# Hybrid encoder layer on eight cores: mean squares taken over by TensorE, the rstd scaling by VectorE, and attention's value product four items behind

## The chip, the cores and the metric

One Trainium2 chip, all 8 cores. Each core computes one half of the sequence of one of the four batch entries. The metric is the device time of the slowest core in microseconds (us).

## The reference, cut to what matters

```python
def rms_norm(x, gain):                     # float32 inside
    return x * rsqrt(mean(x * x, -1) + 1e-6) * gain
hn = rms_norm(h, norm_pre)
u_s, z_s, q, k, v, z_n = split(hn @ w_in)                   # six projections, 512 wide
y_s = s5_bidirectional(u_s, ...)                            # 32 groups, 64-dim complex state, both directions
y_s = gelu(y_s); y_s = y_s * sigmoid(y_s @ w_glu + b_glu) * silu(z_s)
y_n = neighborhood_attention_2d(q, k, v, na_rpb) * silu(z_n)  # 8 heads of 64, window 8 x 16 clamped, learned bias
h = h + rms_norm(concat(y_s, y_n) @ w_out, norm_post)
h = h + sigmoid(h @ w_ple_gate) * rms_norm(p @ w_ple, ple_norm)
```

Shapes: batch 4, sequence 8192 (a grid of 128 x 64 tokens), width 1024, one layer.

## The kernel before, in words

Each core runs four blocks after each other; a barrier of all five engines stands between two blocks. Every engine has its own program, and waits on semaphores that the program writes out by hand; `settle` makes the engine itself wait for the operation it just issued. Activations lie with channels on partitions and 512 tokens along the free axis.

**block_u** makes the SSM input u for all 16 token tiles s (8 of the other half, 8 of its own) and the gate z for the odd ones. GpSimd's queue loads `xs[s]` (float32 in HBM, bf16 in SBUF) four tiles ahead, a load starting once TensorE has finished the tile in that buffer. For each tile ScalarE squares x (`squares`, two halves of 2048 columns, into `sq`). VectorE adds the eight 512-column blocks down to one (`adds(s)`: three instructions, L417 twice and L435), TensorE multiplies that by a matrix of 1/1024 (`mean(s)`, one matmul, L377), and ScalarE turns it into rstd (Ln, Exp with scale -0.5, L338 and L341) and copies it into `rsn` for later. TensorE projects x without the scaling (L406, 32 matmuls for u, 32 more for z), and VectorE scales by rstd while it moves the result out of PSUM (`evict`, L450, two halves each). The PSUM tiles of these halves rotate over three. `mean(s+1)` stands on TensorE behind the matmuls of tile s. Between evictions VectorE also prepares the state space matrices: `powers` (s = 1, 2), `coefs` (s = 4, 9), `bchunk` and `cchunk` (s = 5 to 8 and 10 to 13). SyncE's queue stores u, z and the matrices. At the end of s = 15 VectorE scales the k weights (L585, 8 instructions) and GpSimd multiplies the first x tile of the next block by rstd (L321, two instructions of 2048 columns).

**block_m** runs k = 0 to 16. In each, TensorE does eight projection units (k, v, q or the z_n gate; `unit`, L884 and L882), and for group pair k of the SSM the matrices B and C (L945, L955), the states (L900, L903), the matrices T (L967, L968) and, of k - 1, the outputs. VectorE writes MM (`matrices`, L1020), the angles, moves v and z_n units out of PSUM (L994, L1005), multiplies the states by a rotation (`twist`, L1057), takes the T matrices' first part (`lag0`, L1103), runs the scan (`scan`, L1071, four instructions, 256 and 128 columns), turns back (`untwist`) and makes the cosines. Even k hold q and z_n units, odd k hold k and v units. GpSimd multiplies the x tiles of this block by rstd (`normed`, L781): one call before every even k up to 14, two instructions of 2048 columns, as soon as TensorE has finished the last unit of the k before. In odd k GpSimd's queue also starts the load of an x tile or of a bias table.

**block_a** is the attention: 144 items n = (i, hp, s), 16 for each of nine row tiles i, four (a group m, one pair of heads) for each PSUM tile of outputs; items of i = 0 and i = 8 are half as wide or less. `scores(n)` on TensorE (L1329, two PSUM pairs in turn), exp on ScalarE into E (L1306, four buffers), times the exponentiated bias on VectorE in place (`prob`, L1382), then `weighted` on TensorE (L1353, L1356): values in one bank, the sum of weights in the other. On TensorE `scores(n)` is followed by `weighted(n-2)`. For each group m the sum's reciprocal comes either from VectorE (`reciprocals`, L1391, 16 of 36 groups) or from ScalarE as exp(-ln) (`logs`, L1285 and L1287, 20 of 36); GpSimd multiplies it by the gate z (L1273), and VectorE multiplies the values in PSUM by that and writes the bf16 mix, permuted (`gated`, L1398). `weighted` of group m waits for `gated(m-2)`. At n = 16 ScalarE exponentiates the last bias table tab8 (L1300), whose load GpSimd's queue starts at m = 3.

**block_t** is the output: not touched.

## Time and profile before

| | us |
|---|---|
| median of 3 runs (lowest, highest) | 1415.93 (1415.26, 1415.97) |
| time of the profiled execution | 1414.26 |
| span of its slowest core, core 5 | 1412.7 |
| TensorE busy | 1036.9 (73%) |
| VectorE busy | 1004.7 (71%) |
| ScalarE busy | 630.2 (45%) |
| GpSimd busy | 284.2 (20%) |

The span runs from the first to the last instruction of core 5; the other cores lie between 1398.0 and 1411.9 us. The execution's own time is 1.6 us over the span and 1.7 us under the median. In a row, PE is TensorE's matmuls, DVE VectorE, ACT ScalarE, POOL GpSimd; busy shares are averages over blocks with different limits, so each block is read by itself. The blocks meet near 298, 813 and 1066 us.

### The profile page before, as it was taken

The page shows a single profiled execution, that of the slowest core. Times are in us where ns is not written, and L with a number is a line of the kernel's source. Part 1 is how long each engine was busy: PE and PEld are TensorE (multiplying, and loading weights), DVE is VectorE, ACT ScalarE, POOL GpSimd, SP SyncE. Part 2 cuts the span into 40 slices and gives each one's busy share as a digit, 9 for nine tenths or more (in the row PEclk, how much of TensorE's full clock was granted, in tenths as well). Part 3 has the DMA queues.
Part 4 walks back from the last instruction along what each step waited for, and adds up shares of the span by engine and source line. Part 5 has one row for each costly group of instructions (what it writes and reads, how often), then busy time and mean ns, then how long its engine had stood idle before and what let it go on. Part 6 is the DMA issues. An engine that isn't in the chain of part 4 may idle for free. (4 is left out here: it accounts for less than half of the span.)

```text
span 1412.7 us, 21528 instructions; the slowest of 8 cores (1398.0 to 1412.7 us)
## 1 busy us (share of the span) xinstructions
PE 1036.9 (73%) x6624; PEld 512.1 (36%) x6624; DVE 1004.7 (71%) x1405; ACT 630.2 (45%) x975; POOL 284.2 (20%) x279
## 2 busy tenths in 40 slices
PE   2666768735679797797878544666754999999986
PEld 0222323313345353453545322333331444444442
DVE  1678889687576777777775225777773788888884
ACT  1453334202344343443534265656553656566542
POOL 2000000052020211202100001122120344554443
PEclk9788888978799998998999856777675999999998
DMA  9947877983233433343324464654205344443331
GB/s 182 179 75 149 167 148 142 202 147 79 67 105 118 120 88 87 104 143 94 96 83 133 142 201 113 178 154 128 72 27 137 108 134 141 140 132 122 117 108 60
DMA packets 87135, 173.91 MB, mean 123 GB/s; under 512 B 17776, under 2 KB 58864, under 8 KB 82672
## 3 DMA queue, kind: packets, MB, share of 16 engines
q1 hardware_dynamic: 80256, 128.10, 28.9%
q0 software_dynamic: 6768, 44.44, 19.5%
q8 instruction: 56, 0.92, 0.3%
q14 instruction: 55, 0.45, 0.1%
HBM read 153.76 MB, written 61.08 MB: 152 GB/s over the span
## 5 line engine op out<-in xcount | busy, mean ns | idle before, releaser
L1353 PE MATMUL ps<-sb_E,sb_Vb 128*64 128x256 bf16 (+4 forms) x1088 | 99.9, 311 | 74.8 <-DVE sb_E L1382 70.0
L1382 DVE TENSOR_TENSOR sb_E<-sb_E,sb_x 128x1024 bf16<-128x1024 bf16 (+3 forms) x128 | 83.7, 671 | 83.9 <-ACT sb_E L1306 83.4
L1306 ACT ACTIVATE sb_E<-ps 128x1024 bf16<-128x1024 f32 (+5 forms) x144 | 113.6, 811 | 57.2 <-PE ps L1329 56.3
L1629 PE MATMUL ps<-sb_wgate,sb_h1T 128*128 128x512 bf16 x512 | 118.1, 384 | 13.2 <-DVE sb_h1T L1650 11.4
L884 PE MATMUL ps<-sb_x,sb_wk 128*128 128x512 bf16 x288 | 86.9, 456 | 50.8 <-DVE sb_zg L1005 38.5
L406 PE MATMUL ps<-sb_x,sb_wu 128*128 128x512 bf16 x480 | 121.8, 418 | 0.0
L1353 PEld LDWEIGHTS ps<-sb_E,sb_Vb 128*64 128x64 bf16 x1088 | 59.7, 135 | 112.2 <-issue 109.3
L1071 DVE TENSOR_TENSOR_SCAN sb_R<-sb_rho,sb_wr 128x256 f32<-128x256 f32 x64 | 94.3, 1474 | 6.6
L1524 POOL TENSOR_TENSOR sb_et<-sb_et,sb_h 128x1024 f32<-128x1024 f32 x32 | 91.1, 2848 | 11.8 <-DVE sb_et L1639 11.8
L1329 PE MATMUL ps<-sb_Qb,sb_Kb 64*128 64x256 bf16 (+3 forms) x544 | 60.1, 305 | 44.2 <-DMA sb_Kb<-k_d 24.8
L1273 POOL TENSOR_TENSOR sb_rd<-sb_rd,sb_Zb 128x512 f32<-128x512 f32 (+1 forms) x36 | 41.9, 1165 | 222.7 <-DVE sb_rd L1391 146.7
L1629 PEld LDWEIGHTS ps<-sb_wgate,sb_h1T 128*128 128x128 bf16 x512 | 48.5, 99 | 82.1 <-issue 30.1
L406 PEld LDWEIGHTS ps<-sb_x,sb_wu 128*128 128x128 bf16 x480 | 50.9, 106 | 68.3 <-issue 21.2
L808 ACT ACTIVATE sb_Ks<-ps 128x512 bf16<-128x512 f32 x36 | 21.5, 598 | 109.3 <-PE ps L884 80.5
L882 PE MATMUL ps<-sb_wv,sb_x 128*128 128x512 bf16 x288 | 69.3, 385 | 0.0
L1589 PE MATMUL ps<-sb_wout,sb_mixn 128*128 128x512 bf16 x256 | 67.5, 387 | 2.2 <-DVEq L1663 2.2
L1589 PE MATMUL ps<-sb_wout,sb_x 128*128 128x512 bf16 x256 | 67.3, 386 | 0.0
L1566 ACT ACTIVATE sb_h1b<-sb_h 128x1024 bf16<-128x1024 f32 x32 | 33.9, 1058 | 72.9 <-DVE sb_h L1665 72.9
L884 PEld LDWEIGHTS ps<-sb_x,sb_wk 128*128 128x128 bf16 x288 | 31.4, 113 | 94.2 <-issue 75.3
L366 ACT ACTIVATE sb_sq<-sb_x 128x2048 bf16<-128x2048 bf16 x32 | 59.2, 1898 | 14.1 <-DMA sb_x<-xs 14.1
L781 POOL TENSOR_TENSOR sb_x<-sb_x,sb_rsn 128x2048 bf16<-128x2048 bf16 x16 | 65.1, 4092 | 0.2
L406 PE MATMUL ps<-sb_x,sb_wz 128*128 128x512 bf16 x256 | 58.6, 387 | 6.1 <-DVE sb_ust L450 6.1
(206 smaller groups left out, 2205.2 us busy)
## 6 DMA issues: line engine op xcount, KB each, us to landing
sb_xo<-xo SPq DMA_DIRECT2D x32, 512.0 KB, 4.1
out<-sb_et SPq DMA_DIRECT2D x32, 512.0 KB, 3.3
sb_x<-xs POOLq DMA_DIRECT2D x15, 1024.0 KB, 11.8
sb_x<-xn POOLq DMA_DIRECT2D x9, 1024.0 KB, 9.0
u_d<-sb_ust SPq DMA_DIRECT2D x128, 64.0 KB, 2.8
...
```

The lines of the kernel that those rows point to most:

```text
L406: ins = q.matmul(B.pair(k)[:, (ct % 2) * 512:(ct % 2) * 512 + 512], lhsT=w[:, kt, ct * 128:(ct + 1) * 128], rhs=x[:, kt, :], start=(kt == ...
L781: q.tensor_tensor(out=xs, in0=xs, in1=P.rsn[:, i + 1, :].unsqueeze(1).broadcast_to([128, 4, 512]), op=ALU.mult).then_inc(s_hn, 1)
L882: ins = q.matmul(B.f32(k), lhsT=x[:, kt, cs], rhs=wv[:, kt, :], start=(kt == 0), stop=(kt == 7))
L884: ins = q.matmul(B.f32(k), lhsT=W[nm][:, kt, cs], rhs=x[:, kt, :], start=(kt == 0), stop=(kt == 7))
L1071: e.settle(q.tensor_tensor_scan(out=R[:, ri, dst], data0=P.rho[:, d, k:k + 1].broadcast_to([128, n]), data1=wr[:, ri, src], initial=0.0, o ...
L1306: B.emptied(k, q.activation(out=E[n % 4][:, 0:2 * m].rearrange("p (h m) -> p h m", h=2), in_=B.pair(k).rearrange("p (h m) -> p h m", h=2)[ ...
L1329: ins = q.matmul(B.pair(k)[:, 512 * h + kb * nq:512 * h + kb * nq + nq], lhsT=Kb[(i + kb) % 3][rows, hp, 128 * s:128 * s + 128], rhs=rhs, ...
L1353: ins = q.matmul(ps[rows, o0:o0 + c7], lhsT=lhsT, rhs=E[n % 4][:, x0:x0 + c7], start=(n % 4 == 0 and kb == 0), stop=(n % 4 == 3 and kb == ...
L1382: q.tensor_tensor(out=ev, in0=ev, in1=tv, op=ALU.mult).then_inc(s_prob, 1)
L1524: q.tensor_tensor(out=et[u % 4][:], in0=et[u % 4][:], in1=h1[u % 3][:], op=ALU.add).then_inc(s["fin"], 1)
L1589: ins = q.matmul(B.pair(k)[:, 512 * h:512 * h + 512], lhsT=lhsT, rhs=X.wout[:, (kt + 4) % 8, 512 * h:512 * h + 512], start=(kt == 0), stop ...
L1629: ins = q.matmul(B.pair(k)[:, 512 * h:512 * h + 512], lhsT=h1T[(t - 1) % 2][:, kt, :], rhs=X.wgate[:, kt, 512 * h:512 * h + 512], start=(k ...
```

## The change

1. block_u: `adds` and its tile `ssum` are gone. `mean(s)` is now eight matmuls of 512 columns that sum the eight blocks of `sq` in PSUM, each half waiting for its half of the squares. `squares(s)` waits for `mean(s-2)`.
2. block_u: the k weights are scaled ahead of the evictions of s = 15 instead of behind them. `bchunk` stands between the two u evictions of its tile. The multiply of the first x tile by rstd goes from GpSimd to the end of VectorE's program.
3. block_m: `normed` goes from GpSimd to VectorE, in even k between `angles(k+1)` and unit 8k+4.
4. block_a: `weighted` runs four items behind, E has six buffers. Once a group is complete, VectorE multiplies the values in PSUM by the gate into a float32 SBUF tile `nz`; GpSimd multiplies `nz` by the reciprocal and writes the permuted bf16 mix. VectorE takes 9 reciprocals and ScalarE 27. `weighted` of group m waits for the gate multiply of m-2 and for the first reading of its sum. tab8 is exponentiated at n = 64.

```diff
@@ block_u, ScalarE and TensorE
-                e.wait_ge(s_ssum, s - 1)
+                B.wait_full(e, ("ms", s - 2))
 ...
-                e.wait_ge(s_ssum, s + 1)
                 B.wait_empty(e, k)
-                B.filled(k, q.matmul(B.f32(k), lhsT=ones[:], rhs=ssum[s % 2][:], start=True, stop=True))
+                for kt in range(8):
+                    if kt % 4 == 0:
+                        e.wait_ge(s_sq, 2 * s + 1 + kt // 4)
+                    ins = q.matmul(B.f32(k), lhsT=ones[:], rhs=sq[s % 2][:, kt, :], start=(kt == 0), stop=(kt == 7))
+                B.filled(k, ins)
@@ block_u, VectorE
             for s in range(16):
+                if s == 15:
+                    P.d_wk.wait(e, 0)
+                    for kt in range(8):
+                        q.tensor_scalar(out=P.wk[:, kt, :], in0=P.wk[:, kt, :], scalar1=P.npre[:, kt:kt + 1], scalar2=None,
+                                        op0=ALU.mult).then_inc(P.s_wk, 1)
                 evict("u", s, 0)
-                if s + 1 < 16:
-                    adds(s + 1)
+                if s in d_chunk:
+                    bchunk(d_chunk[s])
                 evict("u", s, 1)
 ...
+            e.wait_ge(s_halo, 16)
+            P.d_x[0].wait(e, 3)
+            for h in range(2):
+                xs = xb[0][:, 4 * h:4 * h + 4, :]
+                q.tensor_tensor(out=xs, in0=xs, in1=P.rsn[:, 0, :].unsqueeze(1).broadcast_to([128, 4, 512]),
+                                op=ALU.mult).then_inc(P.s_hn, 1)
@@ block_m, VectorE
                     if i == 3 and k + 1 < 16:
                         angles(k + 1)
+                    if i == 3 and k % 2 == 0 and k <= 14:
+                        normed(k // 2)
@@ block_a, which groups take VectorE's reciprocal
-            odd = [x for x in range(36) if x % 9 in (1, 3, 5, 7)]
+            odd = [x for x in range(36) if x % 4 == 2]
@@ block_a, GpSimd
-                q.tensor_tensor(out=r, in0=r, in1=z, op=ALU.mult).then_inc(s_rz, 1)
+                q.tensor_tensor(
+                    out=X.mixn[:, hp, :].rearrange("p (j c r) -> p j c r", j=8, c=8)[:, :, :, r0:r0 + nr],
+                    in0=nz[m % 2][:, 0:64 * nr].rearrange("p (c r j) -> p j c r", c=8, r=nr),
+                    in1=rd[m % 2][:, 0:64 * nr].rearrange("p (c r j) -> p j c r", c=8, r=nr), op=ALU.mult).then_inc(s_mix, 1)
@@ block_a, TensorE
-            for n in range(NI + 2):
+            for n in range(NI + LAG):
                 if n < NI:
                     scores(n)
-                if n >= 2:
-                    weighted(n - 2)
+                if n >= LAG:
+                    weighted(n - LAG)
@@ block_a, VectorE
+                q.tensor_tensor(out=o, in0=v, in1=z, op=ALU.mult).then_inc(s_nz, 1)
 ...
-                if n >= 6 and n % 4 == 2:
-                    reciprocals((n - 6) // 4)
-                if n >= 7 and n % 4 == 3:
-                    gated((n - 7) // 4)
+                if n >= LAG + 4 and n % 4 == 0:
+                    gated((n - LAG - 4) // 4)
+                    reciprocals((n - LAG - 4) // 4)
```

## Rows read from the trace of the kernel before

**Rows 1.** Windows, one per block (cut near): length, busy of PE PEld DVE ACT POOL.

```profile
0.00:298.00 298.00, 191.60 (x784) 80.95 (x784) 211.19 (x280) 98.34 (x91) 24.29 (x38) 0.87 0.81 154
298.00:813.00 515.00, 392.30 (x2528) 214.36 (x2528) 359.66 (x673) 196.29 (x405) 73.87 (x36) 0.90 0.39 106
813.00:1066.00 253.00, 146.73 (x1776) 77.73 (x1776) 165.11 (x196) 150.57 (x190) 45.19 (x43) 0.70 0.43 122
```

**Rows 2.** Groups of instructions on TensorE, block_u: busy, mean ns, idle before it.

```profile
L377 PE MATMUL ps<-sb_ssum,sb_ones 128*128 128x512 bf16 x16 | 7.7, 482 | 65.6 <-DVE sb_ssum L435 65.6
```

**Rows 3.** Waits of VectorE from 59 to 298 us: total, times, longest.

```profile
DVE sb_zst L450 <- PE ps L406: 10.5, 7, 2.3
DVE sb_ust L450 <- DMA u_d<-sb_ust: 6.0, 1, 6.0
```

**Rows 4.** Timeline of block_u, two tiles with their chunks: start, duration.

```profile
128.16 0.38 PE L377 MATMUL ps<-sb_ssum,sb_ones 128*128 128x512 bf16 x1
...
139.88 2.01 DVE L417 TENSOR_TENSOR sb_sq<-sb_sq 128x2048 bf16<-128x2048 bf16 x2
...
142.41 1.22 DVE L450 TENSOR_TENSOR sb_ust<-ps,sb_rso 128x1024 bf16<-128x1024 f32 x1
...
159.15 0.38 PE L377 MATMUL ps<-sb_ssum,sb_ones 128*128 128x512 bf16 x1
```

**Rows 5.** Windows, block_u from 120 us: the last three are clock, DMA share, GB/s.

```profile
120.00:286.00 166.00, 122.65 (x506) 52.33 (x506) 135.08 (x153) 52.20 (x48) 5.80 (x11) 0.88 0.83 159
```

**Rows 6.** Timeline, end of block_u and first matmul of block_m.

```profile
287.08 10.02 DVE L585 TENSOR_SCALAR sb_wk<-sb_wk,sb_npre 128x512 bf16<-128x512 bf16 x8
...
298.10 3.40 PE L884 MATMUL ps<-sb_x,sb_wk 128*128 128x512 bf16 x8 [12.27 <-PEq L588]
```

**Rows 7.** Timeline of block_m: the scans of k = 2, 4, 13, 15, GpSimd's multiply.

```profile
410.12 10.88 DVE L1071 TENSOR_TENSOR_SCAN sb_R<-sb_rho,sb_wr 128x256 f32<-128x256 f32 x4
...
467.69 10.89 DVE L1071 TENSOR_TENSOR_SCAN sb_R<-sb_rho,sb_wr 128x256 f32<-128x256 f32 x4
468.82 8.14 POOL L781 TENSOR_TENSOR sb_x<-sb_x,sb_rsn 128x2048 bf16<-128x2048 bf16 x2
...
730.61 2.54 DVE L1071 TENSOR_TENSOR_SCAN sb_R<-sb_rho,sb_wr 128x256 f32<-128x256 f32 x4
...
778.67 2.54 DVE L1071 TENSOR_TENSOR_SCAN sb_R<-sb_rho,sb_wr 128x256 f32<-128x256 f32 x4
```

**Rows 8.** Timeline of VectorE in k = 4, first operations behind the angles.

```profile
456.21 0.75 DVE L1005 SCALAR_TENSOR_TENSOR sb_zg<-sb_tz,ps 128x256 bf16<-128x256 bf16 x2 [2.21 <-ACT sb_tz L821]
458.15 2.54 DVE L1057 TENSOR_TENSOR sb_tt<-ps,sb_rt 128x384 f32<-128x384 f32 x4 [1.20 <-PE ps L903]
```

**Rows 9.** Timeline, start of block_m (k = 0 and 1).

```profile
306.10 3.88 DVE L1116 TENSOR_SCALAR sb_npre<-sb_npre 128x8 f32<-128x8 f32 x1
...
338.38 11.04 DVE L1071 TENSOR_TENSOR_SCAN sb_R<-sb_rho,sb_wr 128x256 f32<-128x256 f32 x4
...
363.68 0.60 ACT L808 ACTIVATE sb_Ks<-ps 128x512 bf16<-128x512 f32 x1 [28.82 <-DMA k_d<-sb_Ks]
```

**Rows 10.** Groups by form in block_a (L1353: all forms, from the page).

```profile
L1382 DVE TENSOR_TENSOR sb_E<-sb_E,sb_x 128x1024 bf16<-128x1024 bf16 x56 | 48.5, 880 | 26.3 <-ACT sb_E L1306 26.3
L1391 DVE RECIPROCAL sb_rd<-ps 128x512 f32<-128x512 f32 x12 | 40.2, 3350 | 0.0
...
L1398 DVE TENSOR_TENSOR sb_mixn<-ps,sb_rd 128x512 bf16<-128x512 f32 x28 | 30.0, 1073 | 13.3 <-POOL sb_rd L1273 13.3
...
L1273 POOL TENSOR_TENSOR sb_rd<-sb_rd,sb_Zb 128x512 f32<-128x512 f32 x28 | 36.5, 1303 | 148.0 <-DVE sb_rd L1391 113.2 <-ACT sb_rd L1287 34.7
...
L1353 PE MATMUL ps<-sb_E,sb_Vb 128*64 128x256 bf16 (+4 forms) x1088 | 99.9, 311 | 74.8 <-DVE sb_E L1382 70.0
...
L1285 ACT ACTIVATE sb_rd<-ps 128x512 f32<-128x512 f32 x16 | 9.5, 596 | 27.6 <-PE ps L1353 27.6
...
L1300 ACT ACTIVATE sb_tab<-sb_tab 128x3584 bf16<-128x3584 bf16 x1 | 3.2, 3191 | 10.0 <-DMA sb_tab<-tab 10.0
```

101 lines of the change are left out of this document (40 added, 61 removed).

## The prediction

> **What bounds the kernel now.** I read the windows by block first, since each block has its own limit [rows 1]. Of the three that change, block_u has VectorE busy 211 of 298 us against TensorE's 192, block_m has TensorE ahead (392 of 515) and block_a nobody (165, 151 and 147 of 253). A share alone says little, so next I read what TensorE waits for. In block_u its one matmul for the mean costs 0.48 us and is preceded by 65.6 us of idling, all of it for VectorE's sums [rows 2]. VectorE in turn waits for TensorE only 10.5 us after 59 us [rows 3]. So VectorE bounds block_u. In block_m the timeline shows one operation that has two lengths: the four scans take 10.9 us in k = 2 and 4, and 2.54 us in k = 13 and 15; in k = 4 GpSimd's rstd multiply runs from 468.8 to 477.0, inside the long scan [rows 7]. Two k with such a scan last 467.69 - 410.12 = 57.6 us, two without 778.67 - 730.61 = 48.1. In block_a the product on the values waits 70.0 us for VectorE's `prob`, VectorE waits 26.3 us before its wide `prob` for ScalarE's exp, and the mix waits 13.3 us for GpSimd [rows 10]: a ring of short waits, not a full engine.
>
> The sum is made against the profiled execution, 1414.26 us (span 1412.7 and 1.6 us around it); the median is 1.7 us above it.
>
> **block_u.** `adds` costs VectorE 142.41 - 139.88 = 2.53 us each, next operation included [rows 4]; 16 of them are 40.5 us. TensorE gets seven more matmuls per tile; at 191.6 us / 784 = 0.24 us each [rows 1] that is 27 us, hidden in the 65.6 us it idles [rows 2]. A pair of tiles with chunks lasts 159.15 - 128.16 = 31.0 us [rows 4] and would last 26 with VectorE still the limit; TensorE needs 96 projection and 16 mean matmuls for it, 112 x 0.24 = 27 at that mean (an upper bound, it holds cold stretches) and a little less when warm. Moving `bchunk` between two evictions issues nothing new; it lets TensorE run on while VectorE works. What takes from the 40.5: TensorE can be only three half tiles ahead, so behind the long `powers` and `coefs` it becomes the one awaited, which I put at 4 us (bounds: none, and the 10.5 us it is awaited now [rows 3]). And the transfers: from 120 to 286 us the DMA engines are 83% busy [rows 5], 138 us of 166; eleven `adds` (28 us) lie there, which leaves exactly 138. Queues that are never empty cost something: the last u eviction already waited 6.0 us for a store [rows 3]. I take 6 us more (bounds 0 and 15). At the end, 298.10 - 287.08 = 11.0 us pass between the start of the k weight multiplies and block_m [rows 6]; the eight take 10.0, since they sit out most of GpSimd's two multiplies there (L321, the same operation as the one of 8.1 us in [rows 7]). Without that I take 2.7 us for them (bounds 10.0 - 8.1 = 1.9 and 10.0), now ahead of s = 15, and VectorE multiplies x itself, two instructions of 2048 columns at twice the 1.22 us that 1024 take [rows 4] less one start, 2.3 us each: 4.5, and 1 for the barrier. Gain 11.0 - 5.5 - 2.7 = 2.8. Sum: 40.5 - 4 - 6 + 2.8 = **33 us** (20 to 41).
>
> **block_m.** Taking `normed` off GpSimd frees four things. At the start, an 8-column multiply took 3.88 us beside GpSimd's first call and should take 0.2, ahead of the matrices that TensorE needs first: 3.7. The scan of k = 0 took 11.04 [rows 9], 8.5 too long; behind it stand the states' transfer, then on SyncE's queue the load of k = 2 and the store of the k tile, for which ScalarE waits 28.8 us [rows 9] with TensorE behind it: 8.5. Six cycles k = 2 to 12 save 57.6 - 48.1 = 9.5 each, which includes the TensorE idle and the cold matmuls after it. Against this, VectorE gets 8 x 4.5 us. In an even k the place chosen has 2.21 us of idle before the first z_n unit and 1.20 before `twist` [rows 8]; 4.5 - 3.4 = 1.1 us stay, behind which queue the z_n unit, `twist`, `lag0` and so TensorE's T matmuls. In k = 0 and 2 VectorE is early anyway. Sum: 3.7 + 8.5 + 6 x (9.5 - 1.1) - 1.1 (k = 14) = **61.5 us** (48, if all 4.5 us are exposed in four of the cycles, to 68).
>
> The GpSimd queue also holds loads, and no multiply stands before them any more. The Trainium skill, page "SBUF — State Buffer", section "SBUF: two separate sides", says that a VectorE operation with two SBUF inputs and a GpSimd one that reads SBUF exclude each other for a whole instruction. By that rule the gate multiply (one PSUM input) and the reciprocals of block_a are never held, only `prob` is; the sum below counts that.
>
> **block_a.** VectorE's 165.1 us lose 5 long and 2 short reciprocals (5 x 3.35 + 2 x 1.75 = 20.3) and 36 permuted mixes (28 x 1.07 + 8 x 0.6 = 34.9) and gain 36 gate multiplies. Such a form, PSUM times bf16 into float32, is not in the trace; the bounds are half of the 1.22 us that 1024 columns from PSUM take [rows 4], 0.65, and the 1.07 of the permuted one. It is not permuted, so 0.65: 28 x 0.65 + 8 x 0.35 = 21. That leaves 131 us, old holds by GpSimd included. GpSimd's new multiply reads both inputs permuted in steps of 32 bytes. Nearest rows: 1.30 us for today's straight one, and that times 1.65 (VectorE's permuted 1.07 over 0.65), 2.15. I take 1.8, between; 28 x 1.8 + 8 x 0.9 = 58 us for all. How much of that holds `prob` is open: nothing beyond what is there now, or all 58; I take half, 29. VectorE: 160 us. ScalarE: 150.6 + 7 more groups x 2 passes x 0.60 = 159. TensorE: 147 at a mean clock of 0.70 [rows 1], not the limit even if it stays there. VectorE idles 88 us in this block now. The 26.3 and 13.3 us named above go, since a product four items behind finds its `prob` done, and so do tab8's 10.0 us [rows 10], whose load then has 48 items' time; some 3 us of waiting for the first values go too. 35 us stay: first loads, table exps, drain. 160 + 35 = 195 against 253: **58 us** (35 to 75).
>
> The Trainium skill, page "GPSIMD Engine Reference", section "Performance pitfalls for Q7 kernels", says that a read whose inner step exceeds 8 bytes costs about 2.9 cycles per element instead of 1.9. By it the new multiply would take 1.30 x 1.5 = 1.95 us, an estimate, and the sum would be worse by half of 36 x 0.15, 3 us; this speaks against the move to GpSimd but not loudly. No run here shows it yet.
>
> SyncE's queue: q and k tiles for i + 2 are issued once the last product of i is done, now 12 items before they are needed instead of 14, at 1.2 us an item. That is 15 us; I expect them to land in time, but it is the next thing to be late. block_t is the same.
>
> **Sum.** 33 + 61.5 + 58 = 152.5; 1414.3 - 152.5 = 1261.8, plus 1.7 for the median: **1263 us**.
>
> **Rivals.**
> 1. *block_a stays a ring.* GpSimd's multiply takes 2.15 us and holds `prob` every time, or VectorE's and ScalarE's 160 us don't overlap well. Holds of 28 x 2.15 + 8 x 1.1 = 69 us give VectorE 131 + 69 = 200 us; with 35 idle, 235 against 253: gain 18, time 1303. For it: today's idle is spread over many short waits. Against: two more E buffers and four items of distance.
> 2. *Transfers bound block_u.* If the 138 us stretch instead of shrink, only the adds before 120 us and the end help: gain about 33 - 20 = 13, time 1283. For it: 83% [rows 5] and the 6.0 us [rows 3]. Against: only one eviction in the block waits for a store at all, at its end.
> 3. *The long scans are not GpSimd's doing*, so the change doesn't do in block_m what it should. Then 61.5 goes and 8 x 4.5 = 36 is added: 1361. Against: 2.54 and 10.9 us for the same form, and 8.1 us between them is GpSimd's call.
> 4. *Slower:* GpSimd's permuted multiply in block_a is far off both rows and, with `prob` held and the outputs' PSUM and nz tiles waiting for it, becomes the bound. It eats the gain from 36 x (P - 1.8) = 152 on, P = 6.0 us; at 6.5 us the time is 1263 + 36 x 4.7 = 1432. Against: 2048 columns of such a multiply, four times as many, take 8.14 / 2 = 4.1 us [rows 7].
>
> **How the numbers follow.** The forecast 0.73, rivals 0.12, 0.11, 0.02 and 0.02. The forecast's own range: low with u 40, m 66 and a 70 (1240), high with u 25, m 52 and a 45 (1294); both ends at once are unlikely, and rivals 1 and 2 lie within or just past the high one. Range 1238 to 1300. A measurement of this kernel tells about 0.2% from no change, some 3 us. Faster 0.97, same 0.01, slower 0.02.
>
> **What would show it.** In block_u: no wait before the mean, pairs with chunks at 25 to 27 us, block_m's first matmul near 265. In block_m: every set of four scans at 2.55 us; two k in 49 to 50 us; two instructions of 2.3 us before the z_n unit; TensorE's wait for `lag0` in even k about 1 us longer. In block_a: items at about 1.25 us, no wait of the value product for `prob`, GpSimd's multiply near 1.8 us, some `prob` lengthened by it. The forecast is wrong if scans stay long, if VectorE shows idle time for stores in block_u, or if `prob` is held most of the time.

## The result and the profile after

The changed kernel takes 1326.28 us by the median of the first comparison (lowest 1308.62), against 1415.95 for the kernel before. Two of its four executions there fell into a slower state that the chip has, at a lower clock on one die; the undisturbed ones take 1308.6 to 1323.6 us, and the ratio of undisturbed ones is 0.9277 (95% interval 0.9217 to 0.9337). The profiled execution takes 1308.62 us, its slowest core (core 0) spans 1307.0, and the others 1287.9 to 1306.6. So between the spans of the two slowest cores (1412.7 and 1307.0) 105.7 us came where 152.5 were forecast, and the time lies above the range of 1238 to 1300, by the median and by the profiled execution. The windows by block, core 0 (length; busy time of PE, PEld, DVE, ACT, POOL; granted clock; DMA share; GB/s), answer to [rows 1]:

```profile
0.00:286.50 286.50, 208.93 (x896) 89.76 (x897) 171.67 (x234) 98.38 (x91) 16.21 (x36) 0.91 0.83 160
286.50:752.30 465.80, 386.19 (x2528) 212.17 (x2528) 331.95 (x689) 196.78 (x405) 8.28 (x20) 0.93 0.43 118
752.30:957.20 204.90, 133.10 (x1776) 72.09 (x1776) 170.42 (x189) 153.14 (x205) 76.21 (x44) 0.76 0.57 155
957.20:1307.00 349.80, 304.62 (x1536) 138.63 (x1536) 282.59 (x256) 184.96 (x289) 141.56 (x161) 0.96 0.39 119
```

These windows are cut to 0.1 us: block_m begins at its first matmul, block_a and block_t at ScalarE's first table load. Cut in the same way, the profiled core of before has 298.1, 515.0, 259.7 and 339.9. The gains are 11.6, 49.1, 54.9 and -9.9 us, forecast were 33, 61.5, 58 and 0: 21.4, 12.4, 3.1 and 9.9 us are missing, 46.8 in all. By the means of eight cores (the table below) they are 21.7, 45.0, 52.3 and -11.3: block_u ends anywhere from 270.6 to 286.5 us, and the slowest core is one with a late end.

**Block_u.** VectorE lost 39.5 us of work. The means of s = 6, 12 and 14 on TensorE, changed kernel:

```profile
127.65 1.89 PE L371 MATMUL ps<-sb_sq,sb_ones 128*128 128x512 bf16 x8
...
207.25 1.89 PE L371 MATMUL ps<-sb_sq,sb_ones 128*128 128x512 bf16 x8
...
231.84 1.89 PE L371 MATMUL ps<-sb_sq,sb_ones 128*128 128x512 bf16 x8
```

and that of s = 14 before, whose mean of s = 6 starts at 128.16 [rows 4]:

```profile
255.00 0.38 PE L377 MATMUL ps<-sb_ssum,sb_ones 128*128 128x512 bf16 x1
```

From s = 12 to 14 pass 24.6 us, a little under the 25 to 27 of the forecast. But the 11.6 us that block_u gained come from unlike parts. Up to the mean of s = 6 the two kernels are 0.5 us apart; from there to s = 14 it takes 104.2 us instead of 126.8, 22.6 less; and from s = 14 to block_m it takes 54.7 instead of 43.1, 11.6 more. Then the waits of VectorE from 59 us on (total, times, longest), which answer to [rows 3]:

```profile
DVE sb_Bst L412 <- DMA mats_d<-sb_Bst: 15.6, 2, 14.9
DVE sb_zst L436 <- PE ps L401: 12.0, 5, 3.2
DVE sb_ust L436 <- PE ps L401: 12.0, 5, 4.1
```

Before, VectorE waited for TensorE ahead of u evictions too, a line that [rows 3] do not show:

```profile
DVE sb_ust L450 <- PE ps L406: 3.2, 2, 1.8
```

So it is 24.0 us against 13.7 for TensorE, and 15.6 against 6.0 for stores. The DMA engines are not evenly full; a window in the middle of the block (DMA share 0.96), in which nothing is late yet:

```profile
150.00:200.00 50.00, 45.77 (x208) 20.23 (x206) 42.20 (x59) 22.29 (x20) 2.12 (x4) 0.98 0.96 199
```

The timelines of SyncE's queue, VectorE and TensorE show the long one (start, duration, [idle before it and what ended it]):

```profile
222.58 23.06 SPq L271 DMA_DIRECT2D u_d<-sb_ust  x8
...
274.41 0.34 SPq L277 DMA_DIRECT2D zs_d<-sb_zst  x1
286.18 0.34 SPq L715 DMA_DIRECT2D sb_mt<-mats_d  x1
```

```profile
245.28 1.23 DVE L412 TENSOR_TENSOR sb_Bst<-sb_m 128x1024 bf16<-128x1024 f32 x1 [14.93 <-DMA mats_d<-sb_Bst]
...
274.25 4.49 DVE L575 TENSOR_TENSOR sb_x<-sb_x,sb_rsn 128x2048 bf16<-128x2048 bf16 x2
286.89 2.62 DVE L1099 MEMSET sb_Vs<- 128x3072 bf16 x1 [8.15 <-PEq L578]
```

```profile
248.38 9.09 PE L401 MATMUL ps<-sb_x,sb_wu 128*128 128x512 bf16 x32 [14.65 <-DVE sb_ust L436]
...
286.50 3.57 PE L863 MATMUL ps<-sb_x,sb_wk 128*128 128x512 bf16 x8 [13.49 <-PEq L578]
```

Eight u stores take SyncE 23 us to issue, where the eight before them took 5.3, and two matrix stores issued at 215.68 and 217.41 land at 245.19 and 246.21; `bchunk`, which now stands in front of a u eviction, waits for a matrix store, and TensorE with it, whose next 32 matmuls then take 9.09 us instead of 7.07. At the end SyncE issues the last z store at 274.41 and goes on at 286.18, when it has landed. VectorE's multiply of x, 4.49 us as forecast, is done at 278.74 and waits for that: what ends block_u is a store, not the engines. GpSimd had started the load of a whole x tile of block_m 0.8 us before that store, and both land at 285 us.

**Block_m.** All sets of four scans take 2.55 us but one, 2.90. Timelines of VectorE and TensorE in k = 8, an even k:

```profile
565.61 2.55 DVE L1058 TENSOR_TENSOR_SCAN sb_R<-sb_rho,sb_wr 128x256 f32<-128x256 f32 x4
...
576.84 4.48 DVE L996 TENSOR_TENSOR sb_x<-sb_x,sb_rsn 128x2048 bf16<-128x2048 bf16 x2
...
593.48 2.55 DVE L1058 TENSOR_TENSOR_SCAN sb_R<-sb_rho,sb_wr 128x256 f32<-128x256 f32 x4
```

```profile
560.42 0.22 PE L946 MATMUL ps<-sb_Cs,sb_mt 128*128 128x128 bf16 x1 [1.34 <-DVE sb_tm L1090]
...
561.63 1.89 PE L861 MATMUL ps<-sb_wv,sb_x 128*128 128x512 bf16 x8
...
585.69 0.22 PE L946 MATMUL ps<-sb_Cs,sb_mt 128*128 128x128 bf16 x1 [2.58 <-DVE sb_tm L1090]
...
586.91 3.51 PE L863 MATMUL ps<-sb_x,sb_wn 128*128 128x512 bf16 x8
```

The first two stand in an odd k, the last two behind `normed`. TensorE waits 1.24 us longer, about as forecast, but then eight matmuls take 3.51 us instead of 1.89: the granted clock is at the lower of its two levels for them. Two k take 51.0 us instead of the 49 to 50 of the forecast and the 57.6 of [rows 7].

**Block_a.** Groups by form, which answer to [rows 10] (busy, mean ns | idle before it):

```profile
L1374 DVE TENSOR_TENSOR sb_E<-sb_E,sb_x 128x1024 bf16<-128x1024 bf16 x56 | 85.1, 1555 | 0.2
...
L1398 DVE TENSOR_TENSOR sb_nz<-ps,sb_Zb 128x512 f32<-128x512 f32 x28 | 19.0, 679 | 0.0
```

```profile
L1260 POOL TENSOR_TENSOR sb_mixn<-sb_nz,sb_rd 128x512 bf16<-128x512 f32 x28 | 63.4, 2264 | 85.3 <-DVE sb_nz L1398 45.8 <-DVE sb_rd L1383 39.5
```

The gate multiply costs what was forecast (0.68 against 0.65 us) and the idle time before `prob` is gone. But the wide `prob` became 0.68 us longer than in [rows 10], and GpSimd's multiply takes 2.26 us, not 1.8. One of them in the timelines of VectorE and GpSimd:

```profile
840.18 0.68 DVE L1398 TENSOR_TENSOR sb_nz<-ps,sb_Zb 128x512 f32<-128x512 f32 x1
840.78 3.13 DVE L1374 TENSOR_TENSOR sb_E<-sb_E,sb_x 128x1024 bf16<-128x1024 bf16 x2
```

```profile
841.08 2.28 POOL L1260 TENSOR_TENSOR sb_mixn<-sb_nz,sb_rd 128x512 bf16<-128x512 f32 x1 [1.76 <-DVE sb_nz L1398]
```

The end of the gate multiply releases GpSimd. The first `prob` of the two behind it has just begun and takes 0.68 us; the second begins 0.3 us behind GpSimd's multiply and takes 2.53 us, until 0.55 us past its end. On core 0 each of the 28 multiplies of 512 columns holds a `prob` in this way; 28 of the 56 wide ones are long.

**Block_t**, whose code is the same, is 10 us longer. VectorE's add of xo, before (L1665) and after (L1661):

```profile
L1665 DVE TENSOR_TENSOR sb_h<-sb_h,sb_xo 128x1024 f32<-128x1024 f32 x32 | 53.1, 1660 | 6.9 <-DVE sb_h L1660 6.9
```

```profile
L1661 DVE TENSOR_TENSOR sb_h<-sb_h,sb_xo 128x1024 f32<-128x1024 f32 x32 | 75.1, 2347 | 6.5 <-DVE sb_h L1656 6.5
```

In the kernel before this add takes 1.23 us in the tiles 0 to 22 and 2.6 to 3.0 in 23 to 31; after, it is long in 9 to 20 too, and a tile takes about 10.35 us there instead of 9.4. The timelines of VectorE and GpSimd over tiles 8 and 9 show the turn:

```profile
1057.23 1.23 DVE L1661 TENSOR_TENSOR sb_h<-sb_h,sb_xo 128x1024 f32<-128x1024 f32 x1 [0.20 <-DVE sb_h L1656]
...
1066.97 3.38 DVE L1661 TENSOR_TENSOR sb_h<-sb_h,sb_xo 128x1024 f32<-128x1024 f32 x1 [0.20 <-DVE sb_h L1656]
```

```profile
1047.63 0.55 POOL L1516 TENSOR_TENSOR sb_rr<-sb_rr,sb_nhalf 128x1 f32<-128x1 f32 x1
...
1057.35 1.51 POOL L1516 TENSOR_TENSOR sb_rr<-sb_rr,sb_nhalf 128x1 f32<-128x1 f32 x1 [0.45 <-POOL sb_rr L1514]
1058.83 2.36 POOL L1520 TENSOR_TENSOR sb_et<-sb_et,sb_h 128x1024 f32<-128x1024 f32 x1
...
1066.92 2.35 POOL L1520 TENSOR_TENSOR sb_et<-sb_et,sb_h 128x1024 f32<-128x1024 f32 x1
```

One `pow` of GpSimd starts 0.3 us late, falls behind the start of VectorE's add instead of ahead of it and lasts until 0.4 us past its end. VectorE's next operation waits for it, and from the next tile on GpSimd's add begins 0.05 us ahead of VectorE's and holds it for its whole length.

### The profile page after: what moved, and what is told of

The parts are those of the page before. It is cut to its first block and busy times, and to the rows that moved or that the text cites. A ratio compares the mean times of both kernels' runs of the same rounds, so it can differ in the third digit from the quotient of the medians.

```text
span 1307.0 us, 21728 instructions; the slowest of 8 cores (1287.9 to 1307.0 us)
## 1 busy us (share of the span) xinstructions
PE 1032.8 (79%) x6736; PEld 512.6 (39%) x6736; DVE 956.6 (73%) x1368; ACT 633.3 (48%) x989; POOL 242.3 (19%) x261
## 5 line engine op out<-in xcount | busy, mean ns | idle before, releaser
L1374 DVE TENSOR_TENSOR sb_E<-sb_E,sb_x 128x1024 bf16<-128x1024 bf16 (+3 forms) x128 | 118.8, 977 | 39.3 <-ACT sb_E L1296 39.0
L401 PE MATMUL ps<-sb_x,sb_wu 128*128 128x512 bf16 x480 | 109.3, 386 | 19.4 <-DVE sb_ust L436 19.4
L1345 PE MATMUL ps<-sb_E,sb_Vb 128*64 128x256 bf16 (+4 forms) x1088 | 90.8, 291 | 31.6 <-DVE sb_rd L1383 18.0
L1260 POOL TENSOR_TENSOR sb_mixn<-sb_nz,sb_rd 128x512 bf16<-128x512 f32 (+1 forms) x36 | 72.7, 2020 | 136.5 <-DVE sb_nz L1398 90.6
L863 PE MATMUL ps<-sb_x,sb_wk 128*128 128x512 bf16 x288 | 74.8, 407 | 13.5 <-PEq L578 13.5
L1562 ACT ACTIVATE sb_h1b<-sb_h 128x1024 bf16<-128x1024 f32 x32 | 33.9, 1059 | 104.2 <-DVE sb_h L1661 104.2
L1520 POOL TENSOR_TENSOR sb_et<-sb_et,sb_h 128x1024 f32<-128x1024 f32 x32 | 81.5, 2546 | 10.8 <-DVE sb_et L1635 10.8
L1661 DVE TENSOR_TENSOR sb_h<-sb_h,sb_xo 128x1024 f32<-128x1024 f32 x32 | 75.1, 2347 | 6.5 <-DVE sb_h L1656 6.5
L863 PE MATMUL ps<-sb_x,sb_wn 128*128 128x512 bf16 x256 | 69.7, 423 | 0.0
L830 ACT ACTIVATE sb_Ts<-ps 128x384 bf16<-128x384 f32 x64 | 29.7, 491 | 70.5 <-PE ps L947 70.5
L863 PE MATMUL ps<-sb_x,sb_wq 128*128 128x512 bf16 x256 | 60.0, 379 | 0.0
## 6 DMA issues: line engine op xcount, KB each, us to landing
sb_Ub<-u_d SPq DMA_DIRECT2D x32, 256.0 KB, 4.7
```

Source lines behind the costliest of these rows:

```text
L401: ins = q.matmul(B.pair(k)[:, (ct % 2) * 512:(ct % 2) * 512 + 512], lhsT=w[:, kt, ct * 128:(ct + 1) * 128], rhs=x[:, kt, :], start=(kt == ...
L863: ins = q.matmul(B.f32(k), lhsT=W[nm][:, kt, cs], rhs=x[:, kt, :], start=(kt == 0), stop=(kt == 7))
L1260: q.tensor_tensor(out=X.mixn[:, hp, :].rearrange("p (j c r) -> p j c r", j=8, c=8)[:, :, :, r0:r0 + nr], in0=nz[m % 2][:, 0:64 * nr].rearr ...
L1345: ins = q.matmul(ps[rows, o0:o0 + c7], lhsT=lhsT, rhs=E[n % NE][:, x0:x0 + c7], start=(n % 4 == 0 and kb == 0), stop=(n % 4 == 3 and kb == ...
L1374: q.tensor_tensor(out=ev, in0=ev, in1=tv, op=ALU.mult).then_inc(s_prob, 1)
L1520: q.tensor_tensor(out=et[u % 4][:], in0=et[u % 4][:], in1=h1[u % 3][:], op=ALU.add).then_inc(s["fin"], 1)
```

## The experiments

Each changes the changed kernel in one respect (u_half_late in two, best1 in five); ratios are to the kernel before. The blocks are separated by barriers, so what an edit does is read from its block's length: the mean of the eight cores of the profiled execution, with lowest and highest.

| | block_u | block_m | block_a | block_t |
|---|---|---|---|---|
| before | 298.4 (295.7-301.8) | 511.5 | 256.0 | 339.2 |
| changed | 276.7 (270.6-286.5) | 466.5 | 203.7 (201.9-205.3) | 350.5 |
| u_b_behind | 277.6 (271.7-282.2) | 465.2 | 205.6 | 350.8 |
| u_half_x | 270.0 (265.9-274.5) | 465.7 | 204.5 | 350.8 |
| u_late_xn | 268.0 (260.0-277.6) | 475.0 | 204.5 | 350.6 |
| u_half_late | 260.2 (257.5-263.0) | 466.6 | 205.1 | 339.1 |
| m_gp | 276.0 | 510.1 (509.0-511.4) | 203.8 | 340.1 |
| m_split | 275.6 | 456.4 (454.5-459.2) | 204.8 | 351.1 |
| a_no_mul | 274.7 | 465.8 | 188.9 (184.0-194.7) | 339.7 |
| a_straight | 276.1 | 465.9 | 195.6 (192.4-202.1) | 349.9 |
| a_mul_dve | 278.3 | 466.2 | 198.2 (195.0-201.8) | 339.8 |
| t_order | 275.4 | 466.1 | 204.3 | 337.5 (335.7-338.0) |
| t_pad | 275.8 | 466.3 | 204.3 | 339.7 (337.7-341.5) |
| best1 | 270.1 (262.8-277.8) | 457.0 | 200.0 | 337.6 |

Block_u falls into three parts, cut at the means of s = 6 and s = 14 (mean of the eight cores of the same executions, lowest and highest where they differ much):

| | start to s = 6 | s = 6 to 14 | s = 14 to block_m |
|---|---|---|---|
| before | 128.1 | 126.7 | 43.6 (43.0-44.6) |
| changed | 125.4 | 105.1 (104.2-107.4) | 46.3 (42.2-54.7) |
| u_b_behind | 123.9 | 111.2 (111.0-111.6) | 42.5 (40.2-45.2) |
| u_half_x | 124.7 | 104.8 | 40.5 (38.6-44.9) |
| u_late_xn | 125.6 | 105.4 | 37.0 (31.2-46.2) |
| u_half_late | 124.8 | 104.7 | 30.8 (30.7-31.3) |
| best1 | 124.7 | 113.8 (111.0-121.5) | 31.7 (30.7-32.8) |

### Block_u: the place of the wait, or the transfers

```diff
-                if s in d_chunk:
-                    bchunk(d_chunk[s])
                 evict("u", s, 1)
 ...
                 if s in d_chunk:
+                    bchunk(d_chunk[s])
                     cchunk(d_chunk[s])
```

> The changed kernel with bchunk back behind the evictions of its tile, nothing else. In the changed kernel block_m's first matmul starts at 286.5 us on core 0 and 285.2 on core 3, where VectorE waits 15.6 and 14.5 us for a store of the matrices in front of a u eviction, and at 270.6 to 279.1 on the other six. Theory 1 (the place is what costs: bchunk's wait for its store stands in front of an eviction that TensorE needs): no core waits so, block_u ends at 268 to 273 us on all eight, and the kernel takes 1308.6 - 14 = about 1295 us. Theory 2 (the transfers are what is short, and the place only decides who shows it): the waits come back at another store, that of u, VectorE waits 12 us or more for stores on every core, and block_u ends no earlier than 271 us on the best core and at 280 or later on the worst; time 1303 to 1310. The rest of the kernel takes what it took.

Measured: ratio 0.9237 (0.9219 to 0.9255), 1308.2 us. No core waits for a matrix store any more, every core waits 7.8 to 9.6 us for a u store, and block_u is no shorter (277.6 against 276.7). The place decides who shows the wait, not that there is one; it evens out the cores (the slowest ends at 282.2 instead of 286.5). Against theory 2, though, the waiting is 8 to 10 us and not 12. The place is not worth nothing, either: by the table of parts, `bchunk` behind the evictions costs 6.1 us from s = 6 to 14 and gives 3.8 back behind s = 14. So standing between the evictions it did what the change wanted of it, and the stores took that.

```diff
-    P.d_x[L % NX].start(q.dma_start(out=xb[L % NX][:], in_=xsrc(L)))
+    P.d_x[L % NX].start(q.dma_start(out=xb[L % NX][:, 0:4, :], in_=xsrc(L)[:, 0:4, :]))
```

> The changed kernel with the loads of the x tiles 4 to 15 of block_u cut to their first four blocks of eight. What it leaves out: half of these tiles, whose upper half keeps older data; every instruction of the engines stays. Block_u ends at 270.6 to 286.5 us in the changed kernel, and VectorE waits 6 to 16 us for stores on each core; with bchunk behind the evictions it waits 7.8 to 9.6 us for one u store on each core and ends at 271.7 to 282.2. Theory 1 (bytes in flight are short: the stores wait behind the x loads, which are half of the DMA time): with 12 MB less to read the waits for stores vanish on all cores (below 2 us), block_u ends at 255 to 262 us, and the kernel takes about 1290 us. Theory 2 (the stores wait for themselves: eight issues of 64 small packets for each tile on one queue): VectorE still waits 6 us or more for stores on most cores and block_u ends at 268 or later.

Measured: 1300.73 us, ratio 0.9199 (0.9172 to 0.9225). Between the two: 6.7 us shorter, but 6.5 to 11 us of waiting for one store stay on every core. On core 0 they end at 235 us and on the cores 1, 3 and 4 at 249 to 255, where the loads in flight are the k weights and block_m's tiles, which this edit leaves whole. All that is gained lies behind s = 14 (40.5 us instead of 46.3); from s = 6 to 14, where the DMA engines of the changed kernel are up to 96% busy, half the bytes of x change nothing (104.8 against 105.1).

```diff
-                else:
+                elif L < 18:
                     P.d_x[L % NX].start(q.dma_start(out=xb[L % NX][:], in_=dr["xn"][L - 16]))
@@ block_m, GpSimd, behind the load of wn
+            for L in (18, 19):
+                P.d_x[L % NX].start(q.dma_start(out=xb[L % NX][:], in_=dr["xn"][L - 16]))
```

> The changed kernel with the loads of the third and fourth tile of block_m moved from the end of block_u to GpSimd's program in block_m, behind the weights; nothing is left out. The last z store of block_u is issued at 274.4 us on core 0 and block_m starts at 286.5, when it has landed. Theory 1 (loads that block_u does not need are in the way of the stores that end it): the last store lands in 6 to 8 us instead of 12, block_u ends 5 us earlier on the mean of the cores (264 to 281), block_m is not longer by more than 1 us since these tiles are needed 80 and 130 us into it, and the time is about 1304. Theory 2 (a store of 512 KB takes its 12 us anyway): the end of block_u and the time stay within 2 us.

Measured: 1308.47 us, ratio 0.9253 (0.9234 to 0.9271). SyncE's queue and VectorE at the end of block_u, core 0:

```profile
256.26 0.34 SPq L277 DMA_DIRECT2D zs_d<-sb_zst  x1
260.76 0.34 SPq L715 DMA_DIRECT2D sb_mt<-mats_d  x1
```

```profile
261.47 2.62 DVE L1101 MEMSET sb_Vs<- 128x3072 bf16 x1 [1.00 <-PEq L578]
```

SyncE goes on 4.5 us after it issued the last store instead of 11.8, and the barrier now costs VectorE 1.0 us, not 8.15. Block_u is 8.7 us shorter on the mean, and block_m 8.5 longer: its first u tile shares the engines with the same two loads, and TensorE waits 7.6 us for it on core 0. The expectation that block_m would not pay was wrong; nothing was gained, only moved.

```diff
@@ u_half_x, and in block_m, GpSimd:
             for k in range(18):
+                if k == 0:
+                    B.wait_full(e, ("p", 3))
+                    for L in (18, 19):
+                        P.d_x[L % NX].start(q.dma_start(out=xb[L % NX][:], in_=dr["xn"][L - 16]))
```

> The changed kernel with the x tiles 4 to 15 of block_u loaded by half (the upper half keeps older data, which is what it leaves out) and the third and fourth tile of block_m loaded behind block_m's first k units instead of in block_u. With the halves alone block_u ended at 265.9 to 274.5 us and VectorE still waited 6.5 to 11 us for a store, at 240 us, where the loads in flight are not the halved ones but the k weights and four whole tiles of block_m; with the two tiles late (and at the very start of block_m) it ended at 260.0 to 277.6, and block_m took 9 us more, 7.6 of them TensorE's wait for its u tile. Theory 1 (bytes: what VectorE waits for at the end of block_u are stores that share the DMA engines with loads of 2 MB each): the waits for stores fall below 3 us on every core, block_u ends at 252 to 259 us, and block_m, whose two tiles now load behind its first u tile, takes 466 to 469. Theory 2 (the stores' own queue): 6 us or more of waiting for stores stay on most cores and block_u ends at 262 or later.

Measured: 1282.46 us, ratio 0.9029 (0.8973 to 0.9085). The waits for stores are 2.6 to 5.5 us, block_u ends at 260.2 us, on all cores within 5.5 us, and block_m pays nothing. Theory 1's limits for the waits (3 us) and for the end of block_u (259) are missed by 2.5 and 4 us on the worst core, but transfers explain 16.5 us of block_u, all but one of them behind s = 14 (30.8 us instead of 46.3). Block_u is 38 us shorter than before. That does not show that the 33 of the forecast were there for the engines' work alone: the kernel before was not run with fewer bytes, and its own end waits for a store too.

### Block_m: whose doing the scans are, and what normed costs on VectorE

```diff
@@ block_m: normed from VectorE's i == 3 back to the end of GpSimd's loop
+                if k % 2 == 0 and k <= 14:
+                    normed(e, q, k // 2)
```

> The changed kernel with normed of block_m back on GpSimd, as in the kernel before; nothing else. Theory 1 (GpSimd's two long multiplies hold the scans): the four scans of k = 0, 2, 4 and so on take about 10.9 us together again and 2.55 in odd k, two k take 57 to 58 us instead of 51.0, and block_m 505 to 512 us instead of 466: of the 49 us that the change brought there, 3.7 at the start and what block_u's end leaves it are not this. Theory 2 (the scans were long because of something else that the change removed, as the multiplies at the end of block_u): they stay at 2.55 us and block_m at 460 to 470. Time by theory 1 about 1352.

Measured: 1339.14 us, ratio 0.9439 (0.9381 to 0.9497). Block_m is back at 510.1 us. VectorE and GpSimd in one even k, core 3 (three of the four scans in one row):

```profile
452.65 10.10 DVE L1061 TENSOR_TENSOR_SCAN sb_R<-sb_rho,sb_wr 128x128 f32<-128x128 f32 x3
...
484.15 2.55 DVE L1061 TENSOR_TENSOR_SCAN sb_R<-sb_rho,sb_wr 128x256 f32<-128x256 f32 x4
```

```profile
452.99 8.14 POOL L771 TENSOR_TENSOR sb_x<-sb_x,sb_rsn 128x2048 bf16<-128x2048 bf16 x2
```

So 43.6 of the mean's 45.0 us in block_m hang on this one move, and the third rival of the prediction is out.

```diff
                     if i == 3 and k % 2 == 0 and k <= 14:
-                        normed(k // 2)
+                        normed(k // 2, 0)
 ...
                     lag0(k, 3)
+                if k % 2 == 0 and k <= 14:
+                    normed(k // 2, 1)
                 unit(8 * k + 6)
```

> The changed kernel with the two halves of normed apart: the first stays behind the angles, the second goes behind the last lag0, in front of the n unit 8k+6, where VectorE waits 1.70 us for ScalarE in an even k. In the changed kernel an even k takes 27.9 us and an odd one 23.05; TensorE waits 2.58 us for lag0 in k = 8 where an odd k has 1.34, and the eight matmuls behind it take 3.51 us instead of 1.89. Theory 1 (4.5 us in one piece make TensorE wait long enough that its clock drops, and the slow matmuls are the larger part of what normed costs): with 2.3 us in each place the wait falls to about 1.3 us, no matmul behind it is slow, an even k takes 25 to 26 us, and block_m loses 7 x 2.4 = 17 us (12 to 20): time about 1292. Theory 2 (VectorE has no room for it at either place: it is the sum of 4.5 us that is exposed): an even k stays within 0.7 us of 27.9 and block_m within 5 us of 465.9.

Measured: 1296.74 us, ratio 0.9166 (0.9149 to 0.9183). Block_m is 10.1 us shorter, between the theories; two k take about 49.5 us instead of 51.0. TensorE's n units from 380 to 690 us on core 1, in the changed kernel and here:

```profile
L863 PE MATMUL ps<-sb_x,sb_wn 128*128 128x512 bf16 x192 | 54.2, 433 | 0.0
```

```profile
L863 PE MATMUL ps<-sb_x,sb_wn 128*128 128x512 bf16 x192 | 45.3, 379 | 0.0
```

These matmuls are all at the higher level now; some v units of the next k (399 instead of 379 ns) are not, and TensorE's wait for `lag0` falls from 40.7 to 32.1 us. Theory 1 has the mechanism, but only half of `normed`'s cost comes back (1.5 of 51.0 - 48.1 = 2.9 us for two k), in part because some slow matmuls only moved by a k.

### Block_a: what GpSimd's multiply costs VectorE

```diff
+            for hp in range(4):
+                e.settle(q.memset(X.mixn[:, hp, :], 0.0))
 ...
-                    out=X.mixn[:, hp, :].rearrange("p (j c r) -> p j c r", j=8, c=8)[:, :, :, r0:r0 + nr],
 ...
+                q.tensor_tensor(out=X.mixn[:, hp, 64 * r0:64 * r0 + 8], in0=nz[m % 2][:, 0:8], in1=rd[m % 2][:, 0:8],
```

> The changed kernel with GpSimd's multiply of block_a cut from 512 (256) columns to 8, all waits kept; mixn is zeroed at the start of the block instead. What it leaves out: the product of gated values and reciprocals, except 8 columns. In the changed kernel VectorE's prob of 1024 columns takes 1.56 us on the mean (56 of them), 0.68 where it is not held by my guess from the form of 768 (0.55), and GpSimd's multiply 2.26 us of 512 columns. Theory 1 (each multiply holds the prob behind the gate for nearly its whole length): the prob of 1024 columns falls to 0.7 us or little above, VectorE's busy time in block_a from 170 to 120 us, and the block, then bound by ScalarE's 153 us and its own start and end, takes 175 to 190 us instead of 204.8. Theory 2 (the long prob is VectorE's own affair, GpSimd only runs beside it): it stays above 1.3 us and the block within 5 us of 204.8.

Measured: 1281.51 us, ratio 0.9062 (0.9025 to 0.9099). The wide `prob`, core 3:

```profile
L1374 DVE TENSOR_TENSOR sb_E<-sb_E,sb_x 128x1024 bf16<-128x1024 bf16 x56 | 37.4, 679 | 3.9 <-ACT sb_E L1296 3.0
```

From 1555 to 679 ns, 56 times: 49 us of VectorE were waiting for GpSimd. VectorE's busy time in the block falls as much, from 170.4 to 121. Block_a falls by only 14.8, since ScalarE (153 us busy) is next: VectorE now idles 27.1 us before the narrower `prob`, 26.5 of them for its exp.

```diff
-                    out=X.mixn[:, hp, :].rearrange("p (j c r) -> p j c r", j=8, c=8)[:, :, :, r0:r0 + nr],
-                    in0=nz[m % 2][:, 0:64 * nr].rearrange("p (c r j) -> p j c r", c=8, r=nr),
 ...
+                q.tensor_tensor(out=X.mixn[:, hp, 64 * r0:64 * (r0 + nr)], in0=nz[m % 2][:, 0:64 * nr],
+                                in1=rd[m % 2][:, 0:64 * nr], op=ALU.mult).then_inc(s_mix, 1)
```

> The changed kernel with GpSimd's multiply of block_a reading and writing its columns in order instead of permuted. What it leaves out: the order of mixn. The permuted multiply takes 2.26 us of 512 columns (1.17 of 256), block_a of the kernel before had an unpermuted one at 1.30. Theory 1 (the permutation is what the multiply costs over 1.30, and VectorE is held for as long as the multiply runs): it takes 1.25 to 1.4 us, the prob of 1024 columns falls from 1.56 to about 1.1 us (the hold halves), and block_a takes 192 to 198 us. Theory 2 (two float32 inputs and a bf16 output cost that much in any order): above 1.8 us, and block_a within 4 us of 204. In block_t nothing was changed; it may take 339 or 350 us.

Measured: 1300.67 us, ratio 0.9168 (0.9109 to 0.9227). GpSimd's multiply, core 0:

```profile
L1260 POOL TENSOR_TENSOR sb_mixn<-sb_nz,sb_rd 128x512 bf16<-128x512 f32 x28 | 41.9, 1496 | 98.0 <-DVE sb_nz L1396 57.3 <-DVE sb_rd L1381 40.7
```

1.50 us, a little over the range of theory 1, the wide `prob` 1138 ns, block_a 195.6 us: both follow the multiply's length. The permutation costs 2264 / 1496 = 1.51 times. The Trainium skill, page "GPSIMD Engine Reference", section "Performance pitfalls for Q7 kernels", has 2.9 against 1.9 cycles for steps over 8 bytes, 1.53 times; the runs agree.

```diff
@@ GpSimd's multiply goes to VectorE, two items behind the gate
+                if n >= LAG + 6 and n % 4 == 2:
+                    mixed((n - LAG - 6) // 4)
```

> The changed kernel with block_a's last multiply (nz by the reciprocal, permuted) on VectorE, two items behind the gate multiply, and GpSimd left with its loads. In the changed kernel GpSimd's 36 multiplies take 72.7 us and the prob of 1024 columns behind each is held: 1.56 us on the mean against 0.68 with the multiply cut away, 49 us in all, and block_a takes 204.8 us against 188 (184.0 to 194.7) with it cut away. Theory 1 (a multiply costs VectorE more by holding it than by being done there): VectorE does it in 1.07 us as it did the permuted mix before (0.6 for half size), 35 us in all against 50 of holding, VectorE's busy time falls from 170 to about 156 us and the block to 193 to 200 us; time about 1300. Block_t then starts in another rhythm of GpSimd and VectorE and may take 339 or 350 us, whatever block_a does. Theory 2 (VectorE was not what bounds block_a, or the multiply waits there for ScalarE's reciprocals and holds up the prob behind it): block_a takes 205 us or more.

Measured: 1291.27 us, ratio 0.9116 (0.9085 to 0.9146). The same multiply on VectorE, core 0:

```profile
L1399 DVE TENSOR_TENSOR sb_mixn<-sb_nz,sb_rd 128x512 bf16<-128x512 f32 x28 | 30.4, 1085 | 0.0
```

VectorE's busy time in the block falls from 170.4 to 149.8 us although it does 35 us more, and block_a by 5.5. Theory 1's price of the multiply (1.07 us), its length of the block (193 to 200) and its direction hold; the busy time fell further than the 156 us that it said.

### Block_t: who comes first

```diff
                     e.wait_ge(s["et"], u + 1)
+                    if t < 32:
+                        e.wait_ge(s["h1"], 2 * t + 2)
```

> The changed kernel with one more wait in block_t: GpSimd's final add of tile t-2 waits until VectorE's add of xo for tile t is done. Block_t takes 349.8 us in the changed kernel and 339.9 before, with the same code. VectorE's add takes 1.23 us in the first 9 tiles of the one and the first 23 of the other and 2.6 to 3.4 us afterwards, and the period of a tile goes from 9.4 to about 10.3 us with it. Theory 1 (who comes first holds the other for the whole operation: where GpSimd's add begins a few tenths ahead of VectorE's, VectorE stands until it is done): with the order fixed VectorE's add takes 1.23 us in all 32 tiles, GpSimd's is held somewhat in its place, the period is 9.4 us, block_t takes 333 to 338 us, the kernel about 1296. Theory 2 (the longer period has another cause, and the long add is only where it shows): the period stays 10.3 us, the idle time moves to VectorE's wait for the final add (it is three tiles behind), and block_t takes 348 us or more.

Measured: 1300.53 us, ratio 0.9179 (0.9151 to 0.9208). VectorE, core 3:

```profile
L1677 DVE SCALAR_TENSOR_TENSOR sb_x<-sb_tzs,sb_x 128x512 bf16<-128x512 bf16 x32 | 45.6, 1426 | 21.1 <-ACT sb_tzs L1549 15.1 <-DVE sb_et L1668 6.1
...
L1663 DVE TENSOR_TENSOR sb_h<-sb_h,sb_xo 128x1024 f32<-128x1024 f32 x32 | 39.2, 1226 | 6.5 <-DVE sb_h L1658 6.5
```

The add is short in all 32 tiles, block_t 13 us shorter. GpSimd's add still costs something: it now holds the small L1677, 1.43 us against 0.86.

```diff
+            for _ in range(5):
-            e.settle(q.memset(nhalf[:], -0.5))
+                e.settle(q.memset(nhalf[:], -0.5))
```

> The changed kernel with four more memsets of one column on GpSimd at the start of block_t, where it idles; nothing else. In the changed kernel block_t's tiles 0 to 8 have the short period (9.4 us) and tile 9 to 20 the long one, on all eight cores; with block_a's multiply cut and four memsets put in block_a, the long one comes only at tile 23, as in the kernel before. Ahead of the change of rhythm one pow of GpSimd starts 0.3 us late (0.45 us of idle before it instead of 0.15), comes behind VectorE's add instead of ahead of it and is held 1.5 us instead of 0.55. Theory 1 (the late start belongs to a place in GpSimd's stream of instructions, so a few more instructions move it): the rhythm changes at another tile, the same one on all cores, and block_t takes 338 to 347 us. Theory 2 (it comes from the state in which block_a leaves the engines or from a transfer): tile 9 again, 350 us.

Measured: 1297.38 us, ratio 0.9175 (0.915 to 0.92). The rhythm turns at tile 23 instead of 9 on all eight cores, and block_t takes 339.7: four useless instructions are worth 11 us. The other runs say the same without being made for it: those that give GpSimd more or fewer instructions ahead of block_t (a_no_mul, a_mul_dve, m_gp, u_half_late) have 339 to 340 us, and those that give it as many (u_b_behind, u_half_x, u_late_xn, m_split, a_straight) 350 to 351. Why GpSimd starts late at that place is open: the runs show that it moves with the number of instructions ahead of it, and nothing of what causes it.

### All five together

> The changed kernel with the five edits together that the runs so far speak for: bchunk behind its tile's evictions, two tiles of block_m loaded behind its first k units, normed in two halves, block_a's last multiply on VectorE, and GpSimd's final add of block_t behind VectorE's. By the sum of what each gave alone: block_u 261 to 270 us on the slowest core (one store wait of 6 to 8 us stays), block_m 457, block_a 198, block_t 338: 1257 to 1265 us, ratio to the kernel before 0.89. If block_u's losses come back in block_m, or the edits disturb each other, it is above 1272.

Measured: 1270.14 us, ratio to the kernel before 0.8948 (0.8911 to 0.8986). Faster than both kernels (two loads placed as in u_half_late, whole tiles), but 5 us over the upper end of what was expected. By the table of parts the end of block_u is as short as in u_half_late (31.7 us), and what is missing lies from s = 6 to 14: 111 us at the least, as in u_b_behind, because `bchunk` stands behind the evictions here, where 105 would be had with it between them. No run has whole tiles, the late loads of u_half_late and `bchunk` between the evictions, so whether that is better in sum is open. The profiled execution takes 1282.4 us, 12 over the median: in it cores 0 and 1 take 121 us for that part, at a granted clock of 0.80 from 120 to 240 us where core 4 has 0.99. Why their clock is lower is open, and it says nothing of the median.

## Why the prediction was wrong, step by step

**Block_u's terms.** The price of `adds` was right (40.5 us; VectorE's busy time fell by 39.5). The step that failed is to count all sixteen of them as time saved, less 4 us for TensorE, 6 for stores and plus 2.8 at the end. In the profiled cores the first part, to the mean of s = 6, has 13.0 us less work for VectorE and is 0.5 us shorter. In the first 60 us VectorE waits for the u weights (30.1 us, 27.1 before), for TensorE (8.4, 5.8) and for rstd; behind that, where `powers` stand, it is TensorE again that it waits for, 11.6 against 3.6. The forecast named this wait behind `powers` and `coefs` and put 4 us to it; its row of 10.5 us left out the 3.2 ahead of the u evictions. All waits for TensorE after 59 us rose by 24.0 - 13.7 = 10.3. From s = 6 to 14 the forecast held: eight `adds` are 20.2 us, and 22.6 came. Behind s = 14 it had 2.8 and the last `adds`, 2.5, as gains, and 11.6 were lost.

*The transfers*, 6 us, were 9.6 (15.6 us of waiting for stores against 6.0) plus 2.0 of slow matmuls behind them. *The end*, +2.8: the k weights took 2.2 us and the x multiply 4.5, both as forecast, but from the multiply's start to block_m pass 12.25 us and not 5.5, because SyncE waits for the last store. Before, that store landed at 296.1, 1.0 us ahead of the end of the weight multiplies at 287.08 + 10.02 = 297.1 [rows 6], so it was not seen.

What was wrong in the thinking is where the DMA engines hurt. The forecast spread "83% busy" over the block. The stretch at 96% kept its pace; what cost time were stores that share the engines with whole tiles loaded for block_m, at 222 to 246 us and at the end, and u_half_x, u_late_xn and u_half_late gain only there. The cost was also looked for at the evictions' own store, while the moved `bchunk` carries a wait for another one in front of an eviction; u_b_behind shows that this decides which wait shows, and hardly the mean. Rival 2 named the transfers, but not so: by it the stretch from 120 us on would not shrink and the part before it would, and it is the other way round. That its gain of 13 lies near the 11.6 of the slowest core is luck; the mean of the cores gained 21.7.

**Block_m's terms.** That the long scans were GpSimd's holding was right (m_gp). The long scans' worth was right in size, 57.6 to 48.1 us for two k without them; `normed`'s exposure was not: 2.9 us for each pair of k, not 1.1, because TensorE's longer wait of 1.2 us was priced and the slow matmuls behind it were not (m_split). From k = 2 to 13 the gain is 320.5 - 278.6 = 41.9 us against 6 x 8.4 = 50.4; from the block's start to k = 2 it is 9.2 against 12.2; from k = 13 to 15 it is -2.9 against -1.1; behind k = 15 it is +0.9. The sum is 49.1. Between k = 2 and 12 the step that failed is the exposure of `normed`, 1.1 for 2.9; that only 9.2 of 12.2 us came at the start is not traced to one of its terms.

**Block_a's terms.** The total (55 against 58) hides errors that cancel. VectorE's own work was put at 131 us, with old holds in it. It is 121 us in a_no_mul, and 149.8 less the 35.3 of the multiply, 114.5, in a_mul_dve (an operation's start overlaps the end of the one before, so neither is exact). The hold is what is left of 170.4: 49 to 56 us against 29. The choice of "half" failed: the gate multiply releases GpSimd just when the next wide `prob` is due, so each of the 28 full multiplies holds one. The Trainium skill, page "SBUF — State Buffer", section "SBUF: two separate sides", has it that whichever starts first has the pair of ports for the whole instruction; the rows agree (GpSimd 0.3 us ahead, `prob` 2.53 us instead of 0.68), and a coin thrown for such a pair is the wrong model where one engine's end starts the other. P was 2.26 us, not 1.8: the base was the 1.30 us of the kernel before with a bf16 input, where the new form has two float32 inputs (1.50 unpermuted). The idle time, 34.5 us, was forecast as 35. The block so takes 204.9 us and not 195; that the gain is only 3.1 short comes from the base, 253 us from windows cut near, where the exact cut has 259.7. Rival 1's hold came true without its ring.

**"block_t is the same"** failed by 10 us, a term put at nothing without a reason. The code was the same and its time was not: it holds a race between two adds that a late start of 0.3 us decides.
